# Building the transposed matrices of a 64x64 triangular inversion by TensorE products or by VectorE transposes

**Profiler page.** The page is one execution under the profiler, slowest core; times in us unless marked ns, Lnnn a source line. Parts: engine busy times, 40 slices in busy tenths (PEclk is TensorE's granted clock), DMA queues, the critical chain, the costliest instruction groups (busy, mean ns, idle before and its releaser), DMA issues.

```text
span 1453.4 us, 25007 instructions; the slowest of 8 cores (1433.0 to 1453.4 us)
## 1 busy us (share of the span) xinstructions
PE 1287.0 (89%) x10393; PEld 923.4 (64%) x10491; DVE 913.6 (63%) x1792; ACT 543.5 (37%) x1161; POOL 200.9 (14%) x168
## 2 busy tenths in 40 slices
PE   8979999998989999699999999999997877687875
PEld 5966776667878769677765888887853223134221
DVE  3896543667787869976455687874226774326763
ACT  4434312154545454352122555552112444202442
POOL 0540210010000015404001000000001233101231
PEclk9977888999999999889999999999799999989998
DMA  7430110068988744310002999998813999996995
GB/s 246 154 116 30 60 31 29 4 219 302 313 270 308 267 147 147 118 57 32 32 16 88 312 323 320 321 316 274 294 38 108 338 340 331 340 330 226 330 343 197
DMA packets 43055, 293.07 MB, mean 202 GB/s; under 512 B 5376, under 2 KB 5760, under 8 KB 8640
## 3 DMA queue, kind: packets, MB, share of 16 engines
q1 hardware_dynamic: 29696, 203.59, 41.3%
q0 software_dynamic: 11520, 83.89, 17.1%
q10 hardware_dynamic: 1728, 4.00, 0.9%
HBM read 291.33 MB, written 0.13 MB: 201 GB/s over the span
## 4 chain that ended last, share of the span: by engine, by line
PE 53%; DVE 19%; DMA 17%; ACT 4%; issue 4%; another core or an unknown queue 1%; POOL 1%; POOLq 0%; SPq 0%; DVEq 0%; ACTq 0%
DMA sb<-in_experts,sb 9%; PE banks L985 8%; PE banks L793 8%; DMA ring<-in_w 7%; PE banks L972 5%; PE banks L548 4%; DVE sb L1397 3%; DVE sb L1141 3%; PE banks L852 3%; PE banks L2342 2%; PE banks L710 2%; PE banks L2096 2%; DVE sb L1169 2%; PE banks L698 2%; PE banks L563 2%
## 5 line engine op out<-in xcount | busy, mean ns | idle before, releaser
L985 PE MATMUL banks<-ff_high,ff_hidden 128*128 128x512 f32 x512 | 175.8, 405 | 18.7 <-DVE ff_hidden L1074 18.4
L2680 DVE SCALAR_TENSOR_TENSOR sb<-sb,banks 128x1024 f32<-128x1024 f32 x80 | 97.6, 1220 | 97.8 <-DMA sb<-in_experts,sb 89.1
L548 PE MATMUL banks<-sb 128*128 128x512 bf16 x426 | 133.7, 403 | 10.4 <-issue 6.7
L972 PE MATMUL banks<-ff_high 128*128 128x256 f32 x496 | 139.7, 282 | 3.2 <-DVE ring_r L1058 3.2
L2342 PE MATMUL banks<-sb 128*64 128x512 f32 x320 | 88.8, 634 | 58.8 <-ACT sb L2837 56.8
L972 PE MATMUL banks<-hT_r,ff_high 128*128 128x256 f32 x496 | 139.0, 280 | 0.0
L972 PE MATMUL banks<-ff_high,ring_r 128*128 128x256 f32 x496 | 138.8, 280 | 0.0
L1397 DVE SCALAR_TENSOR_TENSOR sb<-sb 128x1024 f32<-128x1024 f32 x112 | 131.8, 1220 | 0.0
L563 PE MATMUL banks<-mix_h,mix_w 128*128 128x256 f32 x608 | 115.9, 294 | 15.4 <-POOL ring_r L589 14.7
L1058 DVE TENSOR_TENSOR ring_r<-ring,ff_high 128x1024 fp32r<-128x1024 f32 x64 | 78.2, 1223 | 80.7 <-ACT ff_high L1629 80.7
L985 PEld LDWEIGHTS banks<-ff_high,ff_hidden 128*128 128x128 f32 x512 | 98.5, 192 | 43.0 <-DVE ring_r L1062 21.7
(11 more groups left out here) (377 smaller groups left out, 2336.5 us busy)
## 6 DMA issues: line engine op xcount, KB each, us to landing
ring<-in_w SPq DMA_DIRECT2D x116, 1024.0 KB, 6.9
sb<-in_w_mod SPq DMA_DIRECT2D x48, 1024.0 KB, 9.8
sb<-in_w SPq DMA_DIRECT2D x23, 1024.0 KB, 18.9
sb<-in_post ACTq DMA_DIRECT2D x4, 512.0 KB, 5.6
sb<-in_ctx SPq DMA_DIRECT2D x2, 1024.0 KB, 17.4
sb<-in_ln SPq DMA_DIRECT2D x16, 128.0 KB, 7.8
sb<-in_c_rows ACTq DMA_DIRECT2D x3, 512.0 KB, 4.4
sb<-in_const SPq DMA_DIRECT2D x1, 1448.0 KB, 22.1
```

Source lines behind the costliest of these rows:

```text
L548: pe.matmul(k.psum[bank][:, :], k.zero[:, :], k.zero_row[:, :], start=True, stop=True)
L972: m = pe.matmul(ps[X.banks[u]][:, 0:S], w, h[:, kt, :], start=(kt, i) == (0, 0), stop=(kt, i) == (KT - 1, 2))
L985: m = pe.matmul(ps[4 + 2 * tb + half][:, :], g[:, t], w, start=False, stop=False, skip_group_check=True)
L2680: v.scalar_tensor_tensor(u, u, 1.0, k.banks[:, at * BANK:(at + 2) * BANK], ALU.mult, ALU.mult, accum_out=k.raw_a[:, g:g + 1]).then_inc(k.d ...
```

**Starting point.**

| | before |
|---|---|
| median of 3 runs | 1452.0 us (1451.55 to 1457.43) |
| profiled execution, its time | 1455.87 us |
| its span (slowest core, core 0) | 1453.4 us |
| spans of the eight cores | 1433.0 to 1453.4 us |
| PE busy | 1287.0 us, 89% of the span |
| DVE busy | 913.6 us, 63% |
| ACT busy | 543.5 us, 37% |
| POOL busy | 200.9 us, 14% |
| matmuls of `products` (L793) | 2880 records, 116.8 us, mean 232 ns |
| share of L793 in the chain that ended last | 8% |
| L1278 (add or subtract a product), DVE | 72 passes, 39.9 us |

**Task.**

```
def chunk_gated_delta(q, k, v, g, beta):
    ...
    decay = jnp.exp(jnp.where(lower, gc[..., :, None] - gc[..., None, :], -jnp.inf))
    kb = kc * bc[..., None]
    A = jnp.where(strict, jnp.einsum("bhncd,bhnsd->bhncs", kb, kc) * decay, 0.0)
    rhs = jnp.concatenate([vc * bc[..., None], kb * jnp.exp(gc)[..., None]], axis=-1)
    sol = lax.linalg.triangular_solve(A, rhs, left_side=True, lower=True, unit_diagonal=True)
    u, w = sol[..., :Dv], sol[..., Dv:]
    ...
for l in range(2):          # gated_deltanet calls it for both directions
    ...
    y_delta = gated_deltanet(gqkv, gz, b_f, b_b, a_f, a_b, delta_conv_w[l],
                             delta_A_log[l], delta_dt_bias[l], delta_norm_w[l])
```

**Modification.** The products "p1t" and, on the first three levels, "ty" are no longer made. Where one of T and TT has been updated, the other is written by `v.transpose`, which turns each 32x32 square of the 128x384 group by itself; up to the level before the last, all that is not zero lies in the squares on the diagonal. DT comes from DM in the same way. After D2 it is T that gets its product and TT that is turned; on the levels it is TT that gets its product and T that is turned. The masks for the next level are made before the accumulation of the same group, as soon as that group's y has been copied. One semaphore, `level_ready`, counts the mask and the turn of each group; the product y of a group waits for both. The last level makes its "tyt" products alone, as before.

```diff
@@ layer_jobs
-    j += [(("p1", g), "dve") for g in range(GRP)] + [(("p1t", g), "dve") for g in range(GRP)]
+    j += [(("p1", g), "dve") for g in range(GRP)]
...
-        for g in range(GRP):
-            j += [(("ty", b, g), "dve")] * (b < len(LEVELS) - 1) + [(("tyt", b, g), "dve")]
+        j += [(("tyt", b, g), "dve") for g in range(GRP)]
@@ TensorE
-    for g in range(GRP):
-        products(("p1t", g), k.D2, k.TT, g)
...
-            wait(k.LT_ready, lv * GRP + g + 1)
+            wait(k.level_ready, 2 * (lv * GRP + g) + 2)
             products(("y", lv, g), k.LT, k.T, g)
...
-            if lv < len(LEVELS) - 1:
-                products(("ty", lv, g), k.TT, k.Y, g)
             products(("tyt", lv, g), k.Y, k.TT, g)
@@ VectorE
-    for g in range(GRP):
-        st.done(v.tensor_tensor(part(k.DM, g), part(k.A, g), mask("d4"), ALU.mult))
-    for g in range(GRP):
-        J.evac(v, ("at", g), lay)
-        v.tensor_tensor(part(k.DT, g), part(k.AT, g), mask("d4"), ALU.mult).then_inc(k.D_ready.sem, 1)
+    for g in range(GRP + 1):
+        if g < GRP:
+            st.done(v.tensor_tensor(part(k.DM, g), part(k.A, g), mask("d4"), ALU.mult))
+        if g > 0:
+            st.settle(1 if g < GRP else 0)
+            v.transpose(part(k.DT, g - 1), part(k.DM, g - 1)).then_inc(k.D_ready.sem, 1)
...
+    def turned(to, key, M, g):
+
+        J.evac(v, key, lay)
+        v.transpose(part(to, g), part(M, g)).then_inc(k.level_ready.sem, 1)
...
     for g in range(GRP):
+        J.evac(v, ("at", g), lay)
+        J.evac(v, ("d2", g), lay)
+        blocks_below(0, g)
         accumulate(("p1", g), k.T, g, ALU.add)
-    for g in range(GRP):
-        accumulate(("p1t", g), k.TT, g, ALU.add)
-        J.evac(v, ("p1", g), lay)
-        blocks_below(0, g)
+        turned(k.TT, ("p1", g), k.T, g)
...
         for g in range(GRP):
             if lv < last:
-                accumulate(("ty", lv, g), k.T, g, ALU.subtract)
+                J.evac(v, ("y", lv, g), lay)
+                blocks_below(lv + 1, g)
             accumulate(("tyt", lv, g), k.TT, g, ALU.subtract)
             if lv < last:
-                blocks_below(lv + 1, g)
+                turned(k.T, ("tyt", lv, g), k.TT, g)
```

More of the change, by code:

```diff
@@ L1260, in dve_layer @@
     J.evac(v, ("kk", 1), lay)
-    for g in range(GRP):
-        st.done(v.tensor_tensor(part(k.DM, g), part(k.A, g), mask("d4"), ALU.mult))
-    for g in range(GRP):
-        J.evac(v, ("at", g), lay)
-        v.tensor_tensor(part(k.DT, g), part(k.AT, g), mask("d4"), ALU.mult).then_inc(k.D_ready.sem, 1)
+    for g in range(GRP + 1):
[4 more added lines that the diff above has]
+            v.transpose(part(k.DT, g - 1), part(k.DM, g - 1)).then_inc(k.D_ready.sem, 1)
     wait(k.D_ready)
-    st.settle()
     v.tensor_tensor(k.TT[:, :, :], mask("eye", MATS), k.DT[:, :, :], ALU.subtract).then_inc(k.P0_ready.sem, 1)
@@ L1281, in blocks_below @@
     def blocks_below(lv, g):
-        v.tensor_tensor(part(k.LT, g), part(k.AT, g), mask(LEVELS[lv]), ALU.mult).then_inc(k.LT_ready.sem, 1)
+        v.tensor_tensor(part(k.LT, g), part(k.AT, g), mask(LEVELS[lv]), ALU.mult).then_inc(k.level_ready.sem, 1)
+    def turned(to, key, M, g):
+        J.evac(v, key, lay)
+        v.transpose(part(to, g), part(M, g)).then_inc(k.level_ready.sem, 1)
     for g in range(GRP):
+        J.evac(v, ("at", g), lay)
+        J.evac(v, ("d2", g), lay)
+        blocks_below(0, g)
         accumulate(("p1", g), k.T, g, ALU.add)
-    for g in range(GRP):
-        accumulate(("p1t", g), k.TT, g, ALU.add)
-        J.evac(v, ("p1", g), lay)
-        blocks_below(0, g)
+        turned(k.TT, ("p1", g), k.T, g)
     last = len(LEVELS) - 1
     for lv in range(len(LEVELS)):
-        J.evac(v, ("p1t", GRP - 1) if lv == 0 else ("tyt", lv - 1, GRP - 1), lay)
         if lv == 0:
@@ L1298, in dve_layer @@
             v.tensor_tensor(od, od, bc(k.onorm[:, :].unsqueeze(2), 12, HD), ALU.mult).then_inc(k.od_ready.sem, 1)
+            wait(k.level_ready, 2 * GRP)
         for g in range(GRP):
             if lv < last:
-                accumulate(("ty", lv, g), k.T, g, ALU.subtract)
+                J.evac(v, ("y", lv, g), lay)
+                blocks_below(lv + 1, g)
             accumulate(("tyt", lv, g), k.TT, g, ALU.subtract)
             if lv < last:
-                blocks_below(lv + 1, g)
+                turned(k.T, ("tyt", lv, g), k.TT, g)
     J.evac(v, "cv", lay)
@@ L2985, in build @@
         k.P0_ready = sig("P0_ready", 1)
-        k.LT_ready = sig("LT_ready", len(LEVELS) * GRP)
+        k.level_ready = sig("level_ready", 2 * len(LEVELS) * GRP)
         k.ET_exp = sig("ET_exp", GRP)
```

**Estimate beforehand.** TensorE was taken to set the pace in the inversion. Dropped work takes 4 x 5.59 + 4 x 4.88 = 41.9 us off the kernel before and stalls add 1 us, giving 1411 us, between 1404 and 1424.

**Outcome.** The edit saved 2.8% of the run time.

The changed kernel takes 1412.8 us (median of 10 runs, 1408.93 to 1475.88) against 1457.6 us of the kernel before in the same comparison (median of 10, 1437.91 to 1476.92). The ratio is 0.972, 95% interval 0.965 to 0.979: about 41 us less (0.028 x 1457.6). Runs in which the cores of one die ran at a lower clock than the other's are left out of the ratio, so it is not the quotient of the two medians.

A forecast was written before the change was run, and what follows sets the result against it.

The forecast's parts named there:

- The sum of the dropped work: TensorE in both layers' inversions: dropped products with their warming matmuls save 4 x 5.59 + 4 x 4.88 = 41.9 us.
- The second layer's term: Second layer's inversion at full clock: four rounds of four products with warming matmuls, 4.88 us each, leave the path.
- The turn: VectorE, between accumulation and next y: 32 turns replace 32 additions, each put at 0.55 us from the nearest passes.
- the 0.15 us set down for waits: VectorE, per group: about 0.15 us of waits beside mask, addition and turn of 0.55 each, 1.8 us a group.
- That VectorE stays hidden: Inversion rounds: four groups take 7.2 us on VectorE, under TensorE's 9.8 for eight products; 1 us of stall added.
- The forecast's own slack: Within a round: group 3's turn ends some 6.6 us after the first product; its y starts after about 8.3.
- Even a turn of 0.9 us stays hidden: Inversion rounds: a VectorE turn as long as 0.9 us, not 0.55, would still not hold TensorE up.
- The way to a slower end: Inversion: turns of about 2.5 us, groups 3.75, eight waits of about 6 us, end about 1458 us; chance 0.03.
- Nothing taken back later: Stages after the inversion start earlier with weights already loaded, DMA moving 3 to 27 GB/s, so the gain stays.

The follow-up runs named there:

- the second comparison: The comparison in which all four follow-up kernels ran beside the kernel before; the kernel before had a median of 1446.0 us there.

**Why the prediction was right, and where it was off.**

**The main cause.** The kernel is 2.8% faster (ratio 0.972, 0.965 to 0.979) because TensorE, busy for the whole of the inversion, no longer makes 16 of its products, and the 20 warming matmuls (short bf16 matmuls on zeros) behind them, in each layer: at full clock the stage went from 74.8 to 55.2 us. With those products made again into a bank that nobody reads, and VectorE left as changed, the stage took 74.8 us and the kernel 0.9998 of the time before (0.9959 to 1.0038).

**The time.** 1411 us was forecast, between 1404 and 1424; 1412.8 was measured. That they agree within 2 us is partly luck: the forecast started from 1452.0 us, while the kernel before took 1457.6 us here and 1446.0 in the second comparison. What bears comparing is the difference: 41 us less was forecast, the ratio gives 41 (31 to 51 by its interval), and the stage itself lost 39.2.

**The sum of the dropped work.** It was put at 41.9 us: four rounds of four products at 5.59 us in the first layer, four at 4.88 in the second. On a core at full clock in the second layer in both traces the two layers lost 19.6 us each, 39.2 together. The second layer's term held (4 x 4.88 = 19.5). The first layer's was mis-sized by 2.8 us (22.4 against 19.6): the rows that it was taken from, those of the slowest core, were at a granted clock of 0.81, while on six of the eight cores that stage took 77.7 to 77.9 us before, not 85.6. The slowest core's row is not the typical one, and the clock of a stretch changes from core to core and run to run. On the two cores with 0.81 in the first layer before, it stood at 0.81 in the second layer after: they lost 26.9 and 27.4 us in the first layer and 11.4 and 11.6 in the second, 38.3 and 39.0 together.

**What that time consists of.** The sum took a product and its warming matmul together. With the warming matmuls alone put back the stage took 59.6 us: 15.2 us of a layer's gain are products and 4.4 us are warming matmuls, 0.22 us each.

**The turn.** Taken as 0.55 us from the nearest pass of the same shape, it is 0.58 (32 of 32 within 578 to 581 ns). A group on VectorE (mask, addition, turn) was put at 1.8 us and takes 1.52 where GpSimd rests: the 0.15 us set down for waits did not come, and a pass can start before the one ahead of it has ended (a mask at 668.05, the turn ahead of it until 668.13).

**That VectorE stays hidden.** Right for the change as made: in a later round at full clock the last turn ends 1.92 us before the product that needs it, in the first round 1.17 us, and TensorE was busy for all 55.40 us of the stage; 1 us of waiting in all was forecast. The forecast's own slack, 1.7 us (8.3 - 6.6), counted seven products as 8.3 us; at its 4.88 us for four they are 8.5, and 8.60 was measured. It did not see that a second thing can hold TensorE: the first two y products of the second level need banks that VectorE must have read, and had 0.53 and 0.41 us to spare. "Even a turn of 0.9 us stays hidden" was tested only with 1.2 us (each turn made twice): that cost 4.7 to 5.9 us in each layer. On one core 3.24 us of it lay in the two early rounds, where masks take 1.06 us beside GpSimd and the banks are short. By the slack, 1.92 us over four groups, turns of about 1.05 us would be the limit in the later rounds. In the early ones 0.32 us more per turn is 1.28 us over four turns against 1.17, and 0.64 and 0.96 us over two and three turns against 0.53 and 0.41: by this estimate a turn of 0.9 us would not have stayed hidden there, though it would have cost no more than about a microsecond in a layer.

**The way to a slower end.** A turn of 2.5 us was said to give 1458 us, 1.004 of the time before, by waits of 6 us in eight rounds. With each turn made four times, 2.4 us, the kernel took 1463.1 us, a ratio of 1.014 (1.003 to 1.024). The figure is close by luck, as its step was incomplete: the waits were 17.1 us in a layer, not 24, and 11.1 us more came from TensorE's clock, which stood at its lower level behind the waits (granted clock 0.51), so that a product took 1.54 us in place of 0.91.

**Nothing taken back later.** Right: between the two inversions lie 413.5 us before and 412.7 after, behind the second 706.4 and 707.4. (The DMA rates quoted for it as 3 to 27 GB/s read 0 to 27 in the rows.)

**What to carry to other kernels.**

Where TensorE is busy without a gap and a product only yields the transpose of something already made, give that transpose to an engine that waits for TensorE anyway. Price it first by the slack of one round, the time by which the other engine could be later before TensorE waits: the distance from the first product of a round to the one that needs the last result, less the other engine's time for the whole round, taken in the tightest round and at full clock, since a low clock flatters it. Do the same for each buffer that the other engine must empty before TensorE can write it again: here the banks had 0.41 us to spare where the turns had 1.17 or more. If the moved work outgrows that slack, expect to pay the wait, and possibly the lower clock behind it as well: 17.1 and 11.1 us in a layer with the turns made four times. Take stage times from cores in the same clock state, not from the totals of two slowest cores.

**What the runs showed of the hardware that was not expected.**

GpSimd beside VectorE slows some passes and not others. In one stretch of the changed kernel, 648.23 to 659.70 us, the mask, which reads two SBUF operands, took 0.60 to 1.18 us in place of 0.52, while the turn (one SBUF operand) stayed at 0.58 and the addition (one SBUF, one PSUM operand) at 0.54. Timeline of its core 3, POOL and then DVE:

```profile
648.23 11.47 POOL L1701 TENSOR_TENSOR sb<-sb 128x384 f32<-128x384 f32 x12
```

```profile
650.77 0.58 DVE L1283 STREAM_TRANSPOSE sb<-sb 128x384 f32<-128x384 f32 x1
651.27 0.89 DVE L1278 TENSOR_TENSOR sb<-sb 128x384 f32<-128x384 f32 x1
652.08 0.54 DVE L1273 TENSOR_TENSOR sb<-sb,banks 128x384 f32<-128x384 f32 x1
...
654.37 1.18 DVE L1278 TENSOR_TENSOR sb<-sb 128x384 f32<-128x384 f32 x1
```

The Trainium skill, "SBUF — State Buffer", section "SBUF: two separate sides", says that a VectorE pass with two SBUF inputs and a GpSimd pass that reads SBUF exclude each other at a shared pair of ports for a whole instruction. The rows agree in which passes suffer; no run here held GpSimd back to show the cause.

TensorE's clock fell behind short waits in a busy stream. With each turn made four times, the step from 0.91 to 1.54 us for one product, with a granted clock of 0.51 behind it, came after waits of 1.09 and 2.23 us with one product between them. With each turn made twice it came on core 3 after waits of 0.60 and 1.44 us (then 1.32 and 1.55 us for a product), but not on core 0 after waits of 0.58 and 1.44 us.
